# A hybrid FNet and Mamba-2 SSD backbone on eight cores: the log-dt bias goes into the PSUM matmuls, the decay Exp is batched, and half of the YST scalings change engine

## The chip, the cores and the metric

One Trainium2 chip, eight NeuronCores, each with its own requests and latents and no exchange between them. The time is device microseconds of the slowest core.

## What is computed

Two layers, one with a Fourier mixer and one with a bidirectional Mamba-2 SSD mixer, each between layer norms with adaLN modulation. Two groups pass through them: per core four prompts of 256 tokens (unit 0) and one latent of 1024 tokens with a cached state (unit 1). The change lies in the SSD mixer alone:

```python
def _ssd_scan(x, dt, a, bm, cm, init):       # chunks of 128 tokens
    xdt = x * dt                             # 64 heads of 64, 8 groups of heads
    a_cs = cumsum(dt * a)                    # within a chunk
    lmat = tril(exp(a_cs[l] - a_cs[s]))
    y_diag = einsum(cm, bm, lmat, xdt)
    states = einsum(bm, exp(a_cs[-1] - a_cs), xdt)
    ...                                      # states chained over chunks
    y_off = einsum(cm, states_in, exp(a_cs))

def _ssd_mixer(h, ...):
    dt = softplus(dt_raw + dt_bias)
    y = y_f + flip(y_b) + d_skip * xs
    y = rms_norm(y * silu(z), norm_w)
    return y @ w_out, states
```

## The kernel before

Per unit run, in this order, `phase_L`, `phase_F`, `phase_O` (layer 0) and `phase_L`, `phase_S`, `phase_O` (layer 1), with a barrier behind each. Every instruction goes through `Prog.op`, which keeps for each tile the last writer and the readers and sets semaphore waits from them. An instruction also waits for earlier ones of its own engine that write the same tile, except on PE. Engines run in program order. `mm`, `act`, `tt`, `ts`, `cp`, `tr` and `dma` are helpers, so the profile names one line for each of them (L288 matmul, L299 activation, L302 tensor_tensor, L307 tensor_scalar, L291 transpose) and the tiles tell the work apart.

`phase_S` has three parts.

1. The dt tables, eight steps, one per 128 tokens: a 128x128 projection, bias add on DVE into DT, Exp and Ln on ACT (softplus), DAf = dt x A, DAb as bf16, three f32 matmuls for cumulated sums, OFFD, CDEC and WST by Exp, and a last Ln on DT. DT has a slice for each step; DAf, TOTs and NACS are single.
2. For each of eight groups of heads: the in-projection and a five-tap convolution (PC, ACC, XCT, BT, CT), then the scan of 16 iterations (two directions, eight chunks of 128 tokens). In unit 0 a sequence has two chunks, in unit 1 eight; unit 0 starts from a zero state, so its first chunk has no CT matmul and only copies ST; unit 1 loads a state at the start of each direction.
   - `front_a(i)`: POOL makes XDTD; PE makes G into bank 3 and DVE masks it into Gd; then for each of eight heads three matmuls of 128 columns into banks 4 and 5 (the mask, and the cumulated sums from two sides by a broadcast column of DAb); then ACT one Exp for each head, 128x128, with the column of DT (log dt) as bias, into the single tile Lt.
   - `back(i-1)`, issued behind `front_a(i)`: eight matmuls on MT (bank 6), CT on the state Sbf (bank 7), Bt on XDTD (bank 3). DVE updates ST from bank 3, casts it to Sbf, and makes TMP and YA; YA is stored. In unit 0 the final state is transposed and stored too.
   - `front_b(i)`: DVE makes MT from Lt and Gd.
3. The gating stage, eight steps per group: PE projects z (`zproj`, one step ahead), ACT applies Silu (SZ), POOL the skip (TMP), DVE adds twice to YA and makes YG, ACT squares YG for the RMS sum, PE transposes YG, and ACT scales four 128x128 pieces by the norm weight into YST, a single tile, which SP stores.

Of the kernel before, what the change touches and what calls it, by code (L numbers as in the profile page):

```python
# [10 lines left out]
F32 = mybir.dt.float32  # L11
# [175 lines left out]
def build_nc():  # L187
# [54 lines left out]
    def sb(name, shape, dt, at=None):  # L242
        nbytes = int(np.prod(shape[1:])) * (4 if dt == F32 else 2)
        nbytes = (nbytes + 31) // 32 * 32
        if at is None:
            o = off[0]
            off[0] += nbytes
        else:
            o = at
        assert o + nbytes <= 229376, (name, o, nbytes)  # L250
        return nc.alloc_sbuf_tensor_at(name, list(shape), dt, offset=o)
# [35 lines left out]
    def mm(out, lhsT, rhs, start, stop, reads, writes):  # L287
        return P.op("pe", lambda e: e.matmul(out, lhsT=lhsT, rhs=rhs, start=start, stop=stop), reads, writes)  # L288
# [4 lines left out]
    def act(out, in_, func, reads, writes, bias=None, scale=None):  # L293
        kw = {}
        if bias is not None:
            kw["bias"] = bias
        if scale is not None:
            kw["scale"] = scale
        return P.op("act", lambda e: e.activation(out=out, in_=in_, func=func, **kw), reads, writes)  # L299

    def tt(eng, out, in0, in1, op, reads, writes):
        return P.op(eng, lambda e: e.tensor_tensor(out=out, in0=in0, in1=in1, op=op), reads, writes)  # L302
# [297 lines left out]
    def phase_S(unit):  # L600
# [2 lines left out]
        L_ = 1024 // S_  # L603
        NCH = L_ // 128
        wv = ssd_w_in.rearrange("(k p) n -> p k n", p=128)
        DT = sb("DT", [128, NT, 128], F32)
        DAb = sb("DAb", [128, NT, 128], BF16)
        NACS = sb("NACS", [128, 1, 128], F32)
        OFFD = sb("OFFD", [128, NT, 128], F32)
# [46 lines left out]
        for t in range(NT):  # L656
            bk = t % 2
            b2 = 0
            for k in range(16):
                mm(ps[:, bk, 0:128], HT[:, k, t * 128:(t + 1) * 128], vdt[:, k, :], k == 0, k == 15, [("ring", sdt)], [("ps", bk)])  # L660
            tt("dve", DT[:, t, :], ps[:, bk, 0:128], dtb_b[:], ALU.add, ["dtb_b"], [("ps", bk), ("DT", t)])
            act(DT[:, t, :], DT[:, t, :], AF.Exp, [("DT", t)], [("DT", t)])
            act(DT[:, t, :], DT[:, t, :], AF.Ln, [("DT", t), "onesf"], [("DT", t)], bias=onesf[:, 0:1], scale=1.0)
            tt("dve", DAf[b2][:], DT[:, t, :], A_b[:], ALU.mult, [("DT", t), "A_b"], [("DAf", b2)])
            cp("dve", DAb[:, t, :], DAf[b2][:], [("DAf", b2)], [("DAb", t)])
            mm(ps[:, 2, 0:64], tff[:], DAf[b2][:, 0:64], True, True, ["tff", ("DAf", b2)], [("ps", 2)])
            mm(ps[:, 2, 64:128], tbf[:], DAf[b2][:, 64:128], True, True, ["tbf", ("DAf", b2)], [("ps", 2)])
            mm(ps[:, 2, 128:256], onesf[:], DAf[b2][:], True, True, ["onesf", ("DAf", b2)], [("ps", 2)])
            ts("dve", NACS[:, 0, :], ps[:, 2, 0:128], -1.0, None, ALU.mult, None, [], [("ps", 2), ("NACS", 0)])
            cp("dve", TOTs[b2][:], ps[:, 2, 128:256], [], [("ps", 2), ("TOT", b2)])  # L670
            act(OFFD[:, t, :], NACS[:, 0, :], AF.Exp, [("NACS", 0)], [("OFFD", t)], scale=-1.0)
            act(CDEC[:, t, :], TOTs[b2][:], AF.Exp, [("TOT", b2)], [("CDEC", t)])
            tt("dve", WST[:, t, :], TOTs[b2][:], NACS[:, 0, :], ALU.add, [("TOT", b2), ("NACS", 0)], [("WST", t)])
            act(WST[:, t, :], WST[:, t, :], AF.Exp, [("WST", t)], [("WST", t)])
            tt("dve", WST[:, t, :], WST[:, t, :], DT[:, t, :], ALU.mult, [("WST", t), ("DT", t)], [("WST", t)])
            act(DT[:, t, :], DT[:, t, :], AF.Ln, [("DT", t), ("WST", t)], [("DT", t)])
        TAB = [("DT", t) for t in range(NT)] + [("WST", t) for t in range(NT)]
        pv = ps[:, 2, :].bitcast(BF16)
        pre_xs = [None]
        for g in range(8):  # L680
# [60 lines left out]
            def front_a(i):  # L741
                d, sq, ch, first, last = iters[i]
                p = i % 2
                t = sq * NCH + ch
                T_d, neg_d, mask_d = (tfb, negf, maskf) if d == 0 else (tbb, negb, maskb)
                Tk, nk, mk = ("tfb", "negf", "maskf") if d == 0 else ("tbb", "negb", "maskb")
                nT_d, nTk = (ntfb, "ntfb") if d == 0 else (ntbb, "ntbb")
                c0 = d * 64 + g * 8
                dtv = DT[:, t, c0:c0 + 8].unsqueeze(2).to_broadcast([128, 8, 64])
                wsv = WST[:, t, c0:c0 + 8].unsqueeze(2).to_broadcast([128, 8, 64])  # L750
                xs3 = XS[:, t, :].rearrange("p (h q) -> p h q", h=8)
                tt("pool", XDTD[p][:].rearrange("p (h q) -> p h q", h=8), xs3, wsv, ALU.mult, ["XS", ("WST", t)], [("XDTD", p)])
                mm(ps[:, 3, 0:128], BT[:, t * 128:(t + 1) * 128], CT[:, t * 128:(t + 1) * 128], True, True, ["BT", "CT"], [("ps", 3)])
                tt("dve", Gd[p][:], ps[:, 3, 0:128], mask_d[:], ALU.mult, [mk], [("ps", 3), ("Gd", p)])
                for hb in range(2):
                    bk = 4 + hb
                    for hh in range(4):
                        col = c0 + hb * 4 + hh
                        dab = DAb[:, t, col:col + 1].to_broadcast([128, 128])
                        mm(ps[:, bk, hh * 128:(hh + 1) * 128], identb[:], neg_d[:], True, False, ["identb", nk], [("ps", bk)])  # L760
                        mm(ps[:, bk, hh * 128:(hh + 1) * 128], dab, T_d[:], False, False, [("DAb", t), Tk], [("ps", bk)])
                        mm(ps[:, bk, hh * 128:(hh + 1) * 128], nT_d[:], dab, False, True, [("DAb", t), nTk], [("ps", bk)])
                for hb in range(2):
                    bk = 4 + hb
                    for hh in range(4):
                        col = c0 + hb * 4 + hh
                        hl = hb * 4 + hh
                        act(Lt[:, hl * 128:(hl + 1) * 128], ps[:, bk, hh * 128:(hh + 1) * 128], AF.Exp,
                            [("DT", t)], [("ps", bk), "Lt"], bias=DT[:, t, col:col + 1], scale=1.0)

            def front_b(i):
                p = i % 2
# [70 lines left out]
            for t in range(NT):  # L843
                p = t % 2
                ya = YA[p]
                yk = ("YA", p)
                bkz = t % 2
                act(SZ[p][:], ps[:, bkz, :], AF.Silu, [], [("ps", bkz), ("SZ", p)])
                if t + 1 < NT:
                    zproj(t + 1)  # L850
                tt("pool", TMP[:].rearrange("p (h q) -> p h q", h=8), XS[:, t, :].rearrange("p (h q) -> p h q", h=8),
                   dsk_b[:, g * 8:(g + 1) * 8].unsqueeze(2).to_broadcast([128, 8, 64]), ALU.mult, ["XS", "dsk_b"], ["TMP"])
                tt("dve", ya[:], ya[:], YFLs[p][:], ALU.add, [yk, YFLk[p]], [yk])
                tt("dve", ya[:], ya[:], TMP[:], ALU.add, [yk, "TMP"], [yk])
                tt("dve", YG[p][:], ya[:], SZ[p][:], ALU.mult, [yk, ("SZ", p)], [("YG", p)])
                if t + 2 < NT:
                    dma("sp", ya[:], yfs[(t + 2) * 128:(t + 3) * 128, :], [("yfs", 0, t + 2)], [yk])
                    dma("sp", YFLs[p][:], yfs2[(t + 2) * 128:(t + 3) * 128, :], [("yfs", 1, t + 2)], [YFLk[p]])
                P.op("act", lambda e, t=t, g=g, p=p: e.activation(out=SZ[p][:], in_=YG[p][:], func=AF.Square, accum_out=SSQ[:, t, g:g + 1]),
                     [("YG", p)], [("SZ", p), ("SSQ", t, g)])  # L860
                bkt = 6 + p
                pvt = ps[:, bkt, :].bitcast(BF16)
                for c in range(4):
                    tr(pvt[:, c * 128:(c + 1) * 128], YG[p][:, c * 128:(c + 1) * 128], identb[:], [("YG", p), "identb"], [("ps", bkt)])
                for c in range(4):
                    act(YST[p][:, c, :], pvt[:, c * 128:(c + 1) * 128], AF.Copy, ["nrw"], [("ps", bkt), ("YST", 0)],
                        scale=nrw[:, g * 4 + c:g * 4 + c + 1])
                dma("sp", ysc.rearrange("(c p) t -> p c t", p=128)[:, g * 4:(g + 1) * 4, t * 128:(t + 1) * 128], YST[p][:],
                    [("YST", 0)], [("ysc", g, t)])
        P.op("dve", lambda e: e.reduce_sum(out=RMSR[:], in_=SSQ[:], axis=mybir.AxisListType.X),  # L870
# [111 lines left out]
```

How the kernel before makes its waits and increments, by code:

```python
        def run(e, eng):  # L123
            waited = {}
            def wait(semkey, val):
                if waited.get(semkey, 0) >= val:
                    return
                waited[semkey] = val
                s = dsems[semkey] if isinstance(semkey, tuple) else sems[semkey]
                eng.wait_ge(s, val)
            for o in self.ops[e]:
                need = {}
                for d in o.deps:
                    if need.get(d.sem, 0) < d.val:
                        need[d.sem] = d.val
                if o.dma and o.prev_same_sem is not None:
                    p = o.prev_same_sem
                    if need.get(p.sem, 0) < p.val:
                        need[p.sem] = p.val
                for k, v in need.items():
                    wait(k, v)
                ins = o.fn(eng)
                if o.dma:
                    ins.then_inc(dsems[o.sem], 16)
                elif o.needed:
                    ins.then_inc(sems[e], 1)
            if e == "sp":
                for k, v in final_waits:
                    wait(k, v)
```

## Time and profile before

| | us |
|---|---|
| median of the 2 runs | 7023.5 (6889.72 and 7157.28) |
| profiled execution | 6720.6 |
| its span, slowest core | 6718.8 |
| other cores | 6663.6 to 6714.8 |
| busy: PE, DVE, ACT, POOL | 4592.6, 2858.5, 1975.1, 696.2 |

Busy time is the sum over an engine's instructions; matmuls are pipelined, so PE's is more than the time it needs. In a row of a timeline the first number is the start in microseconds from the span's start, the second the duration; square brackets give the idle time of the engine just before, and what ended it.

### The profile page before, as it was taken

The numbers are of one execution on the slowest core, as the hardware profiler recorded it, in microseconds if no ns is written. First come the engines' busy times: TensorE is split into PE (matmuls) and PEld (weight loads), VectorE is DVE, ScalarE is ACT, GpSimd is POOL, SyncE is SP. The second block draws the span as 40 slices with busy tenths as digits, with TensorE's granted clock in tenths as the row PEclk, the third lists the DMA queues.
The fourth block names the chain that finished last, engine by engine and source line by source line (L and its number), as shares of the span: only waits on it lengthen the run. The fifth ranks groups of instructions, "written<-read, shape, count | busy, mean of one in ns | idle before, by whom it ended". The sixth has DMA issues, their size and how long they took to land.

```text
span 6718.8 us, 88138 instructions; the slowest of 8 cores (6663.6 to 6718.8 us)
## 1 busy us (share of the span) xinstructions
PE 4592.6 (68%) x30304; PEld 2638.1 (39%) x30304; DVE 2858.5 (43%) x4357; ACT 1975.1 (29%) x4193; POOL 696.2 (10%) x662
## 2 busy tenths in 40 slices
PE   1139998546767777668549989892667666667685
PEld 1124444234444445444223333341344444444442
DVE  0032113555555455553541111137456565555535
ACT  0031110145444445550130000103344444444411
POOL 1100000001111111110000000000111111111100
PEclk9999998858888888889769999895788888888887
DMA  9965546124344444427256656750443333443262
GB/s 141 144 112 75 75 59 135 31 31 95 86 76 90 87 92 91 92 76 140 76 158 131 129 123 130 151 95 0 61 82 78 80 67 71 80 83 73 64 139 75
DMA packets 797255, 617.27 MB, mean 92 GB/s; under 512 B 158096, under 2 KB 708240, under 8 KB 790672
## 3 DMA queue, kind: packets, MB, share of 16 engines
q0 software_dynamic: 500000, 269.50, 32.1%
q1 hardware_dynamic: 296816, 342.13, 16.2%
q8 instruction: 249, 4.08, 0.3%
q14 instruction: 190, 1.56, 0.1%
HBM read 746.82 MB, written 134.22 MB: 131 GB/s over the span
## 4 chain that ended last, share of the span: by engine, by line
PE 42%; DVE 21%; DMA 15%; ACT 13%; issue 8%; DVEq 1%; ACTq 0%; SPq 0%; POOL 0%; POOLq 0%
PE ps L288 40%; DVE ACC L310 7%; DMA ring<-w_ada 5%; ACT Lt L299 5%; DMA ring<-fno_w_in 3%; ACT YST L299 2%; DMA ysc<-YST 2%; PE ps L291 2%; ACT PC L315 2%; DVE X L302 2%; DVE Lst L393 1%; DVE Ost L563 1%; DVE ST L302 1%; DVE ACC L307 1%; ACT XCT L299 1%
## 5 line engine op out<-in xcount | busy, mean ns | idle before, releaser
L288 PE MATMUL ps<-HT,ring 128*128 128x512 bf16 x7168 | 1670.8, 397 | 132.3 <-DMA ring<-fno_w_in 132.3
L288 PEld LDWEIGHTS ps<-HT,ring 128*128 128x128 bf16 x7168 | 724.4, 102 | 1039.1 <-issue 279.4
L288 PE MATMUL ps<-ring,YTH 128*128 128x512 bf16 x4096 | 902.2, 384 | 53.9 <-DMA ring<-fno_w_out 24.1
L299 ACT ACTIVATE Lt<-ps,DT 128x128 bf16<-128x128 f32 x2048 | 752.0, 367 | 462.7 <-DVE MT L302 263.7
L288 PEld LDWEIGHTS ps<-ring,YTH 128*128 128x128 bf16 x4096 | 403.4, 99 | 552.0 <-issue 81.4
L316 DVE CAST AA<-ps 128x512 bf16<-128x512 f32 x256 | 156.0, 682 | 1040.0 <-PE ps L288 1040.0
L288 PE MATMUL ps<-ring,HT 128*128 128x256 bf16 (+1 forms) x4352 | 525.5, 284 | 35.5 <-DMA ring<-ssd_w_in 35.5
L310 DVE SCALAR_TENSOR_TENSOR ACC<-PC,cvw,ACC 128x1024 f32<-128x1024 f32 x384 | 493.1, 1284 | 41.9 <-DVE ACC L310 1.8
L288 PEld LDWEIGHTS ps<-ring,HT 128*128 128x128 bf16 x4352 | 440.8, 104 | 100.2 <-issue 40.1
L302 POOL TENSOR_TENSOR XDTD<-XS,WST 128x512 bf16<-128x512 bf16 x256 | 266.1, 1042 | 1167.1 <-PE ps L288 1141.2
L291 PE MATMUL ps<-identb,xn 128*128 128x128 bf16 x512 | 59.7, 308 | 451.2 <-ACT xn L299 445.4
L299 ACT ACT_TABLE_LOAD x44 | 56.5, 1283 | 1029.9 <-DVE Omv L565 497.2
L315 ACT CAST UT<-ps 128x512 bf16<-128x512 f32 x128 | 74.9, 585 | 888.9 <-PE ps L288 888.9
L288 PE MATMUL ps<-negf,identb 128*128 128x128 bf16 x1024 | 248.3, 262 | 83.4 <-ACT Lt L299 82.8
L307 DVE TENSOR_SCALAR ACC<-PC,cvw,cvb 128x1024 f32<-128x1024 f32 x96 | 79.2, 825 | 520.7 <-ACT PC L315 520.7
L288 PE MATMUL ps<-CT,BT 128*128 128x128 bf16 x256 | 60.9, 238 | 321.0 <-ACT CT L299 162.0
L288 PE MATMUL ps<-negb,identb 128*128 128x128 bf16 x1024 | 221.6, 244 | 76.8 <-ACT Lt L299 75.4
L288 PE MATMUL ps<-scT,ring 128*128 128x2 bf16 x1536 | 47.6, 165 | 318.7 <-DMA ring<-w_ada 294.4
L285 POOL DMA_DIRECT2D ring<-ssd_w_in x98 | 112.8, 1152 | 1402.3 <-PE ps L288 987.2
L288 PE MATMUL ps<-DAb,ntfb 128*128 128x128 bf16 x1024 | 252.8, 266 | 0.0
L288 PE MATMUL ps<-tfb,DAb 128*128 128x128 bf16 x1024 | 251.8, 265 | 0.0
L302 DVE TENSOR_TENSOR MT<-Lt,Gd 128x1024 bf16<-128x1024 bf16 x256 | 176.2, 688 | 164.3 <-ACT Lt L299 163.7
(120 smaller groups left out, 6310.1 us busy)
## 6 DMA issues: line engine op xcount, KB each, us to landing
ring<-fno_w_in POOLq DMA_DIRECT2D x64, 1024.0 KB, 12.5
ring<-ssd_w_in POOLq DMA_DIRECT2D x64, 1024.0 KB, 9.3
yfs<-YA SPq DMA_DIRECT2D x256, 256.0 KB, 2.0
ring<-c_dft SPq DMA_DIRECT2D x64, 1024.0 KB, 7.6
ring<-w_ada POOLq DMA_DIRECT2D x48, 1024.0 KB, 27.8
ring<-fno_w_out POOLq DMA_DIRECT2D x32, 1024.0 KB, 10.2
YTH<-ysc SPq DMA_DIRECT2D x32, 1024.0 KB, 14.5
YA<-yfs SPq DMA_DIRECT2D x128, 256.0 KB, 2.9
```

Source lines behind the costliest of these rows:

```text
L285: return P.op(q, lambda e: e.dma_start(out=out, in_=in_), reads, writes, dma=True)
L288: return P.op("pe", lambda e: e.matmul(out, lhsT=lhsT, rhs=rhs, start=start, stop=stop), reads, writes)
L291: return P.op("pe", lambda e: e.transpose(out, in_, ident), reads, writes)
L299: return P.op("act", lambda e: e.activation(out=out, in_=in_, func=func, **kw), reads, writes)
L302: return P.op(eng, lambda e: e.tensor_tensor(out=out, in0=in0, in1=in1, op=op), reads, writes)
L307: return P.op(eng, lambda e: e.tensor_scalar(out=out, in0=in0, scalar1=s1, scalar2=s2, op0=op0, op1=op1), reads, writes)
L310: return P.op("dve", lambda e: e.scalar_tensor_tensor(out=out, in0=in0, scalar=scalar, in1=in1, op0=op0, op1=op1), reads, writes)
L315: return P.op("act", lambda e: e.copy(out=out, in_=in_), reads, writes)
L316: return P.op(eng, lambda e: e.tensor_copy(out=out, in_=in_), reads, writes)
L393: P.op("dve", lambda e, c=c, S=S, x_ap=x_ap: e.bn_stats(out=S["st6"][:, c, :], in_=x_ap[:, c * 512:(c + 1) * 512]), [xk], [(kk, "st6")])
L563: P.op("dve", lambda e, c=c, S=S, x_ap=x_ap: e.bn_stats(out=S["st6"][:, c, :], in_=x_ap[:, c * 512:(c + 1) * 512]), [xk], [(kk, "st6")])
```

## The change

Exp(x + log dt) took log dt as a bias on ACT, one instruction per head. Now log dt is split into two bf16 tables, LDH (rounded) and LDL (the rest), and two more matmuls per head add them to PSUM through the identity. One Exp then serves four heads, a whole bank. DT, with a slice per step, becomes the single tile DTt, which the dt steps share; three DVE instructions per step write LDH and LDL. In the gating stage pieces 2 and 3 of YST are made by DVE. An unused view is removed.

```diff
@@ -603,7 +603,9 @@
         L_ = 1024 // S_
         NCH = L_ // 128
         wv = ssd_w_in.rearrange("(k p) n -> p k n", p=128)
-        DT = sb("DT", [128, NT, 128], F32)
+        LDH = sb("LDH", [128, NT, 128], BF16)
+        LDL = sb("LDL", [128, NT, 128], BF16)
+        DTt = sb("DTt", [128, 128], F32)
         DAb = sb("DAb", [128, NT, 128], BF16)
         NACS = sb("NACS", [128, 1, 128], F32)
         OFFD = sb("OFFD", [128, NT, 128], F32)
@@ -658,10 +660,10 @@
             b2 = 0
             for k in range(16):
                 mm(ps[:, bk, 0:128], HT[:, k, t * 128:(t + 1) * 128], vdt[:, k, :], k == 0, k == 15, [("ring", sdt)], [("ps", bk)])
-            tt("dve", DT[:, t, :], ps[:, bk, 0:128], dtb_b[:], ALU.add, ["dtb_b"], [("ps", bk), ("DT", t)])
-            act(DT[:, t, :], DT[:, t, :], AF.Exp, [("DT", t)], [("DT", t)])
-            act(DT[:, t, :], DT[:, t, :], AF.Ln, [("DT", t), "onesf"], [("DT", t)], bias=onesf[:, 0:1], scale=1.0)
-            tt("dve", DAf[b2][:], DT[:, t, :], A_b[:], ALU.mult, [("DT", t), "A_b"], [("DAf", b2)])
+            tt("dve", DTt[:], ps[:, bk, 0:128], dtb_b[:], ALU.add, ["dtb_b"], [("ps", bk), "DTt"])
+            act(DTt[:], DTt[:], AF.Exp, ["DTt"], ["DTt"])
+            act(DTt[:], DTt[:], AF.Ln, ["DTt", "onesf"], ["DTt"], bias=onesf[:, 0:1], scale=1.0)
+            tt("dve", DAf[b2][:], DTt[:], A_b[:], ALU.mult, ["DTt", "A_b"], [("DAf", b2)])
             cp("dve", DAb[:, t, :], DAf[b2][:], [("DAf", b2)], [("DAb", t)])
             mm(ps[:, 2, 0:64], tff[:], DAf[b2][:, 0:64], True, True, ["tff", ("DAf", b2)], [("ps", 2)])
             mm(ps[:, 2, 64:128], tbf[:], DAf[b2][:, 64:128], True, True, ["tbf", ("DAf", b2)], [("ps", 2)])
@@ -672,9 +674,11 @@
             act(CDEC[:, t, :], TOTs[b2][:], AF.Exp, [("TOT", b2)], [("CDEC", t)])
             tt("dve", WST[:, t, :], TOTs[b2][:], NACS[:, 0, :], ALU.add, [("TOT", b2), ("NACS", 0)], [("WST", t)])
             act(WST[:, t, :], WST[:, t, :], AF.Exp, [("WST", t)], [("WST", t)])
-            tt("dve", WST[:, t, :], WST[:, t, :], DT[:, t, :], ALU.mult, [("WST", t), ("DT", t)], [("WST", t)])
-            act(DT[:, t, :], DT[:, t, :], AF.Ln, [("DT", t), ("WST", t)], [("DT", t)])
-        TAB = [("DT", t) for t in range(NT)] + [("WST", t) for t in range(NT)]
+            tt("dve", WST[:, t, :], WST[:, t, :], DTt[:], ALU.mult, [("WST", t), "DTt"], [("WST", t)])
+            act(DTt[:], DTt[:], AF.Ln, ["DTt", ("WST", t)], ["DTt"])
+            cp("dve", LDH[:, t, :], DTt[:], ["DTt"], [("LDH", t)])
+            tt("dve", DTt[:], DTt[:], LDH[:, t, :], ALU.subtract, ["DTt", ("LDH", t)], ["DTt"])
+            cp("dve", LDL[:, t, :], DTt[:], ["DTt"], [("LDL", t)])
         pv = ps[:, 2, :].bitcast(BF16)
         pre_xs = [None]
         for g in range(8):
@@ -746,7 +750,6 @@
                 Tk, nk, mk = ("tfb", "negf", "maskf") if d == 0 else ("tbb", "negb", "maskb")
                 nT_d, nTk = (ntfb, "ntfb") if d == 0 else (ntbb, "ntbb")
                 c0 = d * 64 + g * 8
-                dtv = DT[:, t, c0:c0 + 8].unsqueeze(2).to_broadcast([128, 8, 64])
                 wsv = WST[:, t, c0:c0 + 8].unsqueeze(2).to_broadcast([128, 8, 64])
                 xs3 = XS[:, t, :].rearrange("p (h q) -> p h q", h=8)
                 tt("pool", XDTD[p][:].rearrange("p (h q) -> p h q", h=8), xs3, wsv, ALU.mult, ["XS", ("WST", t)], [("XDTD", p)])
@@ -759,14 +762,14 @@
                         dab = DAb[:, t, col:col + 1].to_broadcast([128, 128])
                         mm(ps[:, bk, hh * 128:(hh + 1) * 128], identb[:], neg_d[:], True, False, ["identb", nk], [("ps", bk)])
                         mm(ps[:, bk, hh * 128:(hh + 1) * 128], dab, T_d[:], False, False, [("DAb", t), Tk], [("ps", bk)])
-                        mm(ps[:, bk, hh * 128:(hh + 1) * 128], nT_d[:], dab, False, True, [("DAb", t), nTk], [("ps", bk)])
+                        mm(ps[:, bk, hh * 128:(hh + 1) * 128], nT_d[:], dab, False, False, [("DAb", t), nTk], [("ps", bk)])
+                        mm(ps[:, bk, hh * 128:(hh + 1) * 128], identb[:], LDH[:, t, col:col + 1].to_broadcast([128, 128]), False, False,
+                           ["identb", ("LDH", t)], [("ps", bk)])
+                        mm(ps[:, bk, hh * 128:(hh + 1) * 128], identb[:], LDL[:, t, col:col + 1].to_broadcast([128, 128]), False, True,
+                           ["identb", ("LDL", t)], [("ps", bk)])
                 for hb in range(2):
                     bk = 4 + hb
-                    for hh in range(4):
-                        col = c0 + hb * 4 + hh
-                        hl = hb * 4 + hh
-                        act(Lt[:, hl * 128:(hl + 1) * 128], ps[:, bk, hh * 128:(hh + 1) * 128], AF.Exp,
-                            [("DT", t)], [("ps", bk), "Lt"], bias=DT[:, t, col:col + 1], scale=1.0)
+                    act(Lt[:, hb * 512:(hb + 1) * 512], ps[:, bk, :], AF.Exp, [], [("ps", bk), "Lt"])
 
             def front_b(i):
                 p = i % 2
@@ -863,8 +866,12 @@
                 for c in range(4):
                     tr(pvt[:, c * 128:(c + 1) * 128], YG[p][:, c * 128:(c + 1) * 128], identb[:], [("YG", p), "identb"], [("ps", bkt)])
                 for c in range(4):
-                    act(YST[p][:, c, :], pvt[:, c * 128:(c + 1) * 128], AF.Copy, ["nrw"], [("ps", bkt), ("YST", 0)],
-                        scale=nrw[:, g * 4 + c:g * 4 + c + 1])
+                    if c < 2:
+                        act(YST[p][:, c, :], pvt[:, c * 128:(c + 1) * 128], AF.Copy, ["nrw"], [("ps", bkt), ("YST", 0)],
+                            scale=nrw[:, g * 4 + c:g * 4 + c + 1])
+                    else:
+                        ts("dve", YST[p][:, c, :], pvt[:, c * 128:(c + 1) * 128], nrw[:, g * 4 + c:g * 4 + c + 1], None, ALU.mult, None,
+                           ["nrw"], [("ps", bkt), ("YST", 0)])
                 dma("sp", ysc.rearrange("(c p) t -> p c t", p=128)[:, g * 4:(g + 1) * 4, t * 128:(t + 1) * 128], YST[p][:],
                     [("YST", 0)], [("ysc", g, t)])
         P.op("dve", lambda e: e.reduce_sum(out=RMSR[:], in_=SSQ[:], axis=mybir.AxisListType.X),
```

## Rows read from the trace of the kernel before

**Rows 1.** Groups of instructions: line, engine, shapes, count | busy us, mean ns | idle

```profile
L299 ACT ACTIVATE Lt<-ps,DT 128x128 bf16<-128x128 f32 x2048 | 752.0, 367 | 462.7 <-DVE MT L302 263.7 <-PE ps L288 11.4 <-ACT Lt L299 6.1
...
L307 DVE TENSOR_SCALAR HT<-ps,modT 128x128 bf16<-128x128 bf16 x256 | 88.0, 344 | 24.9 <-issue 0.3 <-DVE HT L307 0.2
...
L299 ACT ACTIVATE SZ<-ps 128x512 bf16<-128x512 f32 x128 | 75.5, 590 | 0.2
```

**Rows 2.** Timeline, one iteration of the scan, unit 1, upper clock

```profile
5063.63 0.69 DVE L302 TENSOR_TENSOR MT<-Lt,Gd 128x1024 bf16<-128x1024 bf16 x1
...
5064.41 3.64 ACT L299 ACTIVATE Lt<-ps,DT 128x128 bf16<-128x128 f32 x8 [0.89 <-DVE MT L302]
...
5064.47 0.39 PE L288 MATMUL ps<-XS,MT 128*128 128x64 bf16 x8
...
5065.40 0.69 DVE L302 TENSOR_TENSOR ST<-ST,ps 128x512 f32<-128x512 f32 x1 [0.28 <-PE ps L288]
...
5066.36 0.22 PE L288 MATMUL ps<-negf,identb 128*128 128x128 bf16 x1
...
5066.97 0.22 PE L288 MATMUL ps<-DAb,ntfb 128*128 128x128 bf16 x1
...
5067.54 0.69 DVE L302 TENSOR_TENSOR YA<-ps,TMPy 128x512 f32<-128x512 f32 x1 [0.17 <-DVE TMPy L302]
...
5068.15 0.69 DVE L302 TENSOR_TENSOR MT<-Lt,Gd 128x1024 bf16<-128x1024 bf16 x1
```

**Rows 3.** MT in the first scan of unit 0 and the last of unit 1

```profile
L302 DVE TENSOR_TENSOR MT<-Lt,Gd x16: 681/692/694, 1554.4 to 1623.8; 128x1024 bf16<-128x1024 bf16 x16
...
L302 DVE TENSOR_TENSOR MT<-Lt,Gd x16: 681/682/694, 6256.7 to 6337.4; 128x1024 bf16<-128x1024 bf16 x16
```

**Rows 4.** Stretches (PE, PEld, DVE, ACT, POOL; clock; DMA): scan 0, scan 1, gating

```profile
1935.00:2016.00 81.00, 53.27 (x580) 41.68 (x579) 49.30 (x87) 52.63 (x137) 14.59 (x14) 0.79 0.21 73
...
5031.00:5121.00 90.00, 57.35 (x577) 42.66 (x575) 64.53 (x114) 48.29 (x129) 14.59 (x14) 0.75 0.14 48
...
5123.00:5158.00 35.00, 28.36 (x264) 23.97 (x262) 16.46 (x23) 20.27 (x51) 9.64 (x9) 0.99 0.57 146
```

**Rows 5.** Timeline, scan of unit 1, lower clock

```profile
5069.24 0.64 PE L288 MATMUL ps<-XS,MT 128*128 128x64 bf16 x8
...
5070.84 0.69 DVE L302 TENSOR_TENSOR ST<-ST,ps 128x512 f32<-128x512 f32 x1 [1.20 <-PE ps L288]
...
5072.07 0.31 PE L288 MATMUL ps<-negb,identb 128*128 128x128 bf16 x1
...
5073.99 0.31 PE L288 MATMUL ps<-negb,identb 128*128 128x128 bf16 x1
```

**Rows 6.** Timeline, scan of unit 0

```profile
1570.45 0.69 DVE L302 TENSOR_TENSOR ST<-ST,ps 128x512 f32<-128x512 f32 x1 [0.94 <-PE ps L288]
...
1571.81 0.22 PE L288 MATMUL ps<-negf,identb 128*128 128x128 bf16 x1
...
1573.38 0.39 PE L288 MATMUL ps<-XS,MT 128*128 128x64 bf16 x8
...
1574.12 0.69 DVE L316 COPY ST<-ps 128x512 f32<-128x512 f32 x1 [0.68 <-PE ps L288]
```

**Rows 7.** Timeline, gating stage, unit 1

```profile
5143.27 1.75 ACT L299 ACTIVATE YST<-ps,nrw 128x128 bf16<-128x128 bf16 x4 [0.42 <-DMA ysc<-YST]
...
5145.68 0.69 DVE L302 TENSOR_TENSOR YG<-YA,SZ 128x512 bf16<-128x512 f32 x1 [1.19 <-ACT SZ L299]
...
5147.15 1.74 ACT L299 ACTIVATE YST<-ps,nrw 128x128 bf16<-128x128 bf16 x4
```

**Rows 8.** YG in the first gating stage and the last

```profile
L302 DVE TENSOR_TENSOR YG<-YA,SZ x8: 692/693/1560, 1636.2 to 1665.3; 128x512 bf16<-128x512 f32 x8
...
L302 DVE TENSOR_TENSOR YG<-YA,SZ x8: 692/693/1208, 6350.6 to 6381.7; 128x512 bf16<-128x512 f32 x8
```

**Rows 9.** Timeline, dt tables: Ln of one step and Exp of the next

```profile
1440.84 0.51 ACT L299 ACTIVATE DT<-DT 128x128 f32<-128x128 f32 x2 [0.49 <-DVE WST L302]
```

## The prediction

> **What bounds the kernel now.** I read the page first (busy shares, the forty slices, the costliest groups), then the groups of instructions by form, then the timeline of single iterations of the scan, and last the stretches with their granted clock. The page shows no engine near full for the whole span, so a bound has to be read stage by stage. The change touches only `phase_S`: the dt tables (8 steps per unit), the scan (16 iterations for each of 8 groups, two units: 256), and the gating stage behind each scan (8 steps per group: 128).
>
> *The scan, unit 1.* [rows 1] gives the ACT side: Lt is written by 2048 Exps of 367 ns, eight per iteration. In [rows 2] the reader sees the loop twice over. The eight Exps take 3.64 us (5064.41 to 5068.05), MT starts 0.10 later, runs 0.69, and the next Exps follow 0.09 behind (5063.63 + 0.69 to 5064.41): 3.64 + 0.10 + 0.69 + 0.09 = 4.52 us. That is the loop the change cuts. But DVE makes the same 4.52 us without ACT: MT at 5063.63, eight matmuls on MT at 5064.47, ST add at 5065.40 (it waited 0.28 for PE), then Sbf, TMP, YA without a hole, YA at 5067.54, MT 0.61 later at 5068.15, with no idle time ahead of it. YA's record ends at 5068.23 and MT's begins 0.08 earlier, as DVE's do where the second doesn't need the first, so DVE could not have begun MT sooner either. Both loops end together; removing one leaves the other.
>
> *The scan, unit 0.* Each state lives two iterations, and half of the iterations skip the ST product, TMP and the CT matmul, so DVE has slack and ACT bounds: sixteen MTs from 1554.4 to 1623.8 are 69.4/15 = 4.63 us per iteration [rows 3], near ACT's 4.52.
>
> *TensorE's clock.* The granted clock is 0.79 in a scan of unit 0 and 0.75 in one of unit 1 [rows 4]. With two levels, 1.2 and 2.4 GHz, that is 42% and 50% of the time at the lower. In the gating stage, where PE is busy 28.36 of 35 us, it is 0.99 [rows 4].
>
> **The change, part by part.**
>
> *Exp.* Eight become two of 128x512 from PSUM. Nearest row: SZ, 128x512 from PSUM, 590 ns [rows 1]. Each waits for the one before (same tile), 0.10 as between Lt and MT [rows 2], so 0.59 + 0.10 + 0.59 = 1.3 instead of 3.64. ACT leaves the path in every scan iteration.
>
> *16 more matmuls per iteration* (2 x 8 heads, 128 columns). At the upper clock eleven steps between the first and last matmul of a half take 5066.36 to 5066.97, 55.5 ns each [rows 2]; one operand of these already is a broadcast column, so the new ones should cost the same: 40 in 2.2 us. At the lower clock 18 steps between 5072.07 and 5073.99 are 107 ns each [rows 5]: 40 in 4.3 us. Are they hidden? PE is in order and G(i) waits for ST of iteration i-2, since both use bank 3. So there is a third loop: ST add, G, all bias matmuls, the matmuls on MT and XDTD, ST add.
> Unit 1, upper clock: ST add 0.69, to the first bias matmul 0.27 (5066.09 to 5066.36), 2.2, matmuls up to ST add 0.93 (5064.47 to 5065.40): 4.1 us. Under DVE's 4.52, so hidden; the iteration stays at 4.52.
> Unit 1, lower clock: the last term is 1.60 (5069.24 to 5070.84 [rows 5]): today 0.69 + 0.27 + 24 x 0.107 + 1.60 = 5.13, after it 6.85.
> Unit 0, upper clock, for a pair: the half behind the full update has ST add end to first bias matmul 1571.14 to 1571.81 = 0.67 (the state's transposes lie between), 2.2, and 0.74 from the matmuls on MT to the ST copy (1573.38 to 1574.12) [rows 6], plus 0.69: 4.3. The other half is 4.1 as above. Pair 8.4, 4.2 per iteration, where ACT's is 4.52. PE becomes the bound of unit 0. Lower clock: 4.3 more per pair, about 6.9 per iteration with the longer tail.
>
> *Which clock?* It decides the sign. Today PE in the scan works little at the upper clock (24 short matmuls and the back part in 4.52 us) and the clock falls again and again; where PE works densely it stays up [rows 4]. After the change PE's own stream at the upper clock is 0.9 us longer in a 4.52 (or shorter) iteration, and in unit 0 PE hardly stops. I expect it to stay up once there, and to be low only behind the idle stretches at the start of a group and at state loads: 10% of the time as my value; 0% and today's 42 to 50% are the ends. The Trainium skill ("TensorE: Matmul & The Clock Gate", section "What's actually happening") says that the throttled state is the default and activity releases it; the rows of this case show the same order of stages.
> With 10% low, unit 1: 1/(0.1/6.85 + 0.9/4.52) = 4.68 against 1/(0.5/5.13 + 0.5/4.52) = 4.81 today, -0.13; three intervals per group hang on state loads and not on this (the last group's sixteen MTs take 80.7 us [rows 3], over 15 x 4.81 = 72), so 12 x 8 = 96 intervals, -12 us. Unit 0: 1/(0.1/6.9 + 0.9/4.2) = 4.37 against 4.63, -0.26 x 120 = -31 us. Ends: all at the upper clock, -28 and -52; today's shares, unit 1 5.45 (+0.64 x 96 = +61), unit 0 1/(0.42/6.9 + 0.58/4.2) = 5.03 (+0.40 x 120 = +48).
>
> The Trainium skill (same page, "Back-to-back issue gap") gives 81 ns for a sustained stream of weight load plus 128-column matmul. The row says 55.5 [rows 2]. By that rate 40 would take 3.2 us and each loop about 1.0 us more than in the sum; rival D has a spacing worked out from rows.
>
> *Gating stage.* Two of four YST scalings move from ACT to DVE. They write the same tile, so they still run one after another, and DVE is in order: the next step's two YA adds stand behind them. Today: YST starts 5143.27, then YG 5145.68, YST 5147.15: 3.88 [rows 7]; YG to YST is 1.47. Mean interval of YG 4.16 in the first group, 4.44 in the last [rows 8], 4.39 over all sixteen: the rest is waiting for the single YST tile's store (0.42 in [rows 7]) and for loads. After: YST's two on ACT (1.75/4 each, 0.87), 0.10 to DVE, two of 344 ns (128x128 from PSUM, scalar on DVE [rows 1]) with a 0.10 wait between: 0.44 + 0.27 to the next independent start, add, 0.86 (0.69 + the 0.17 that stands ahead of YA in [rows 2]), add, 0.86, YG, 1.47, YST: 0.87 + 0.06 + 0.44 + 0.27 + 0.86 + 0.86 + 1.47 = 4.83. All of it is one serial chain over ACT and DVE, so it is a floor, +0.44 x 112 = +49 us. If the store's waits come on top, 5.1, +80; if waits for transfers rule anyway, 0. ACT's two saved scalings buy nothing, since SZ ends early and YG waits for the adds.
>
> *dt tables.* DT becomes one tile. Today the next step's add stands before the Ln of this one, and Exp follows Ln at once [rows 9]. After: Ln (ends 0.3 after 1440.84), three DVE operations (cast, subtract, cast) at 0.29 + 0.10, the add 0.28 + 0.10, Exp: 0.10 + 3 x 0.39 + 0.38 = 1.65 later than the Ln's end. 14 steps: +23 us. PE's next matmuls are queued behind these, so it is on the path; hidden it would be 0.
>
> *First iteration.* Twenty bias matmuls of bank 4 come before the first Exp, at the lower clock 2.1 us, about what the shorter Exps return: 0.
>
> **Sum.** -12 - 31 + 49 + 23 = +29 us on the profiled execution's 6720.6 (span 6718.8): 6750, 0.4% slower. The profiled one lies 303 us under the median of the two runs shown (7023.5, from 6889.7 to 7157.3); I put the difference on the median: 7052.
>
> **Rivals.**
> A, the clock stays as it is: the matmuls bind in 42 to 50% of the scan's time. 61 + 48 + 49 + 23 = +181 us, 7204, slower. For: the clock falls today with no long pause of PE; against: PE's share grows. It passes +2% (140 us) from a lower-clock share of about 35% on. Chance 0.15.
> B, transfers rule the gating stage: its +49 falls away: -20, 7003. For: waits on the YST store and the loads are there; against: the serial chain is longer than today's interval with the waits in it. Chance 0.12.
> C, it does what it says: the scan follows DVE in both units at the upper clock. Unit 0's DVE pair without waiting for ACT is 7.3 us or 3.7 per iteration if the matmuls were free: -0.96 x 120 = -115, unit 1 -28, with gating and tables at 0: -143, 6880, the faster side. Against: bank 3 ties G to ST. Chance 0.08.
> D, in a run of 40 weight loads with matmuls the loads don't keep up, and the spacing goes to the middle between the two rows, (55.5 + 107)/2 = 81 ns: 40 take 3.2 us and the loops 5.1 to 5.3. With unit 1 +0.4 x 96 = 38 and unit 0 +0.6 x 120 = 72, with 49 + 23: +182, 7205. Against: runs of twelve hold 55.5 ns to their last matmul. Chance 0.03. This is also where the skill's rate above would lead.
>
> **Numbers.** Forecast 0.62, A 0.15, B 0.12, C 0.08, D 0.03. Its own range: 7000 to 7110. About 2% is what a measurement of this kernel tells from no change. The range over all takes in A's 7204 and most of B and C, and, since the runs shown spread 134 us to each side of their median, goes down to 6840 and up to 7220. Faster by over 2%: the half of C and what the spread gives, 0.08; slower by over 2%: A, D and little more, 0.20; within 2%: 0.72.
>
> **What would show it.** Exp rows of about 0.59 us, two per iteration; MT intervals of 4.5 in unit 1 and 4.2 in unit 0; bias matmuls at 55 ns; ST waiting for PE in unit 0; granted clock over 0.9 in the scan; YG intervals of 4.8 or more, with no idle time ahead of the YA adds; dt steps 1.6 us longer. Wrong: a scan at clock 0.75 (A), YG intervals still at 4.4 (B), MT intervals under 4 (C).

## The result: 1.4% slower, and the profile after

The changed kernel takes 1.0138 times the time of the kernel before (95% interval 1.0119 to 1.0156), about 93 us more, where +29 was forecast. That is within 2%, as forecast, and 7023.5 x 1.0138 = 7120 lies in the range over all (6840 to 7220), just above the forecast's own (7000 to 7110). The median of all executions, taken anew for both kernels, is 6954.9 us against 6893.1. The profiled execution took 6819.4 us against 6720.6. In some executions the clock of a whole die is lower; all comparisons here leave those dies out, and "median core" is the median, over the undisturbed dies, of the median of a die's four cores.

The scan did what the sum said, and better. The gating stage did much worse. Stretches of a scan in unit 0 and in unit 1, as in [rows 4] (the columns are the same):

```profile
1769.00:1839.00 70.00, 53.07 (x825) 46.30 (x823) 47.09 (x86) 24.49 (x40) 14.58 (x14) 0.96 0.25 84
5099.00:5184.00 85.00, 60.52 (x826) 49.99 (x825) 62.61 (x112) 20.39 (x33) 14.59 (x14) 0.90 0.14 51
```

The third column from the right is TensorE's granted clock: 0.96 and 0.90 where it was 0.79 and 0.75, though PE now has 16 matmuls more per iteration. The Exps and the new matmuls, among the costliest groups (answering [rows 1]):

```profile
L288 PE MATMUL ps<-LDH,identb 128*128 128x128 bf16 x2048 | 467.9, 228 | 0.0
...
L299 ACT ACTIVATE Lt<-ps 128x512 bf16<-128x512 f32 x512 | 305.7, 597 | 655.4 <-DVE MT L302 524.9
```

Lt takes 512 instructions of 597 ns instead of 2048 of 367 ns, and ACT now idles 524.9 us in all for MT, twice as long as before. ACT left the path, but its place was not empty. MT in the first scan of unit 0, answering [rows 3], and one of unit 1:

```profile
L302 DVE TENSOR_TENSOR MT<-Lt,Gd x16: 674/681/692, 1578.7 to 1641.9; 128x1024 bf16<-128x1024 bf16 x16
...
L302 DVE TENSOR_TENSOR MT<-Lt,Gd x16: 681/681/691, 5104.1 to 5181.4; 128x1024 bf16<-128x1024 bf16 x16
```

63.2/15 = 4.21 us per iteration instead of 4.63 in unit 0; 77.3 us for the fifteen in unit 1, where the same scan took 79.2 before. All of this was in the forecast to within a few tenths of a microsecond per iteration. The gating stage, one step of it, answering [rows 7]:

```profile
5405.13 1.04 POOL L302 TENSOR_TENSOR TMPy<-XS,dsk_b 128x512 f32<-128x512 bf16 x1 [4.53 <-DVE YA L302]
5405.16 1.56 DVE L302 TENSOR_TENSOR YG<-YA,SZ 128x512 bf16<-128x512 f32 x1 [0.17 <-DVE YA L302]
...
5407.50 0.81 ACT L299 ACTIVATE YST<-ps,nrw 128x128 bf16<-128x128 bf16 x2
5408.20 0.59 ACT L299 ACTIVATE SZ<-ps 128x512 bf16<-128x512 f32 x1
5408.41 0.68 DVE L306 TENSOR_SCALAR YST<-ps,nrw 128x128 bf16<-128x128 bf16 x2 [1.69 <-ACT YST L299]
5409.00 0.68 DVE L302 TENSOR_TENSOR YA<-YA,YFL 128x512 f32<-128x512 f32 x1
...
5409.86 0.69 DVE L302 TENSOR_TENSOR YA<-YA,TMPy 128x512 f32<-128x512 f32 x1 [0.17 <-DVE YA L302]
5410.70 1.04 POOL L302 TENSOR_TENSOR TMPy<-XS,dsk_b 128x512 f32<-128x512 bf16 x1 [4.52 <-DVE YA L302]
5410.80 1.49 DVE L302 TENSOR_TENSOR YG<-YA,SZ 128x512 bf16<-128x512 f32 x1 [0.24 <-PE ps L288]
```

The serial chain that the prediction wrote down stands here link by link: two scalings on ACT, two on DVE, the two YA adds behind them, YG, and YST again. One link is wrong: YG lasts 1.56 and 1.49 us, not 0.69. Each time it starts beside POOL's TMP, which waits for the same YA add: POOL at 5405.13 for 1.04 us, YG 0.03 later, and YG ends 0.55 us after POOL does (0.547 to 0.550 us in all 111 cases of this trace in which POOL began first). Over the whole trace, and in one gating stage of unit 1 (answering [rows 8]):

```profile
L302 DVE TENSOR_TENSOR YG<-YA,SZ x128: 692/1492/1562, 1654.2 to 6477.9; 128x512 bf16<-128x512 f32 x128
...
L302 DVE TENSOR_TENSOR YG<-YA,SZ x8: 692/1492/1560, 5399.6 to 5438.2; 128x512 bf16<-128x512 f32 x8
```

The median YG is 1492 ns, and 38.6/7 = 5.51 us lie between two of them; the mean of all sixteen stages is 5.59, against 4.39 before. The dt steps, answering [rows 9] by the interval of DAf, before and after:

```profile
L302 DVE TENSOR_TENSOR DAf<-DT,A_b x8: 291/292/293, 1436.7 to 1473.8; 128x128 f32<-128x128 f32 x8
```

```profile
L302 DVE TENSOR_TENSOR DAf<-DTt,A_b x8: 292/292/294, 1449.2 to 1498.0; 128x128 f32<-128x128 f32 x8
```

37.1/7 = 5.30 became 48.8/7 = 6.97, +1.67.

**Where the time went**, from the two traces of core 0 (after less before, us):

| stretch | forecast | measured |
|---|---|---|
| scan, unit 0, 120 intervals | -31 | -56 |
| scan, unit 1, 120 intervals | -12 | -20 |
| gating, 112 intervals | +49 | +135 |
| dt tables, 14 steps | +23 | +23 |
| from a scan's end to gating, and from gating to the next scan | 0 | -26 |
| Fourier phase of unit 1, untouched | 0 | +23 |
| the rest, mostly ahead of the first dt step | 0 | +20 |
| span | +29 | +99 |

Core 0 is the slowest core and not the typical one in every row. On the other seven the scan of unit 0 gained 53 to 58 us too, that of unit 1 only 8 to 16, and the gating stage lost 137 to 153. Part of the last rows isn't the change's: a second trace of the kernel before (e8) reaches the first dt step 12 us later than the first one did.

### The profile page after: what moved, and what is told of

Same layout as the page of the kernel before. It is cut to its first block, busy times and chain, and to the rows that moved or that the text cites. A ratio compares the mean times of both kernels' runs of the same rounds, so it can differ in the third digit from the quotient of the medians.

```text
span 6817.8 us, 93343 instructions; the slowest of 8 cores (6776.1 to 6817.8 us)
## 1 busy us (share of the span) xinstructions
PE 4675.2 (69%) x34400; PEld 2775.5 (41%) x34400; DVE 3007.6 (44%) x4661; ACT 1433.1 (21%) x2401; POOL 697.2 (10%) x662
## 4 chain that ended last, share of the span: by engine, by line
PE 49%; DVE 23%; DMA 13%; issue 8%; ACT 5%; DVEq 1%; SPq 0%; ACTq 0%; POOL 0%; POOLq 0%
PE ps L288 47%; DVE ACC L310 7%; DMA ring<-w_ada 5%; DMA ring<-fno_w_in 3%; DVE YG L302 2%; PE ps L291 2%; DVE ST L302 2%; ACT PC L315 2%; DVE X L302 2%; DVE YA L302 1%; DVE Lst L393 1%; DVE Ost L563 1%; DVE ACC L307 1%; DVE MT L302 1%; ACT XCT L299 1%
## 5 line engine op out<-in xcount | busy, mean ns | idle before, releaser
L288 PE MATMUL ps<-LDH,identb 128*128 128x128 bf16 x2048 | 467.9, 228 | 0.0
L288 PE MATMUL ps<-LDL,identb 128*128 128x128 bf16 x2048 | 467.8, 228 | 0.0
L299 ACT ACTIVATE Lt<-ps 128x512 bf16<-128x512 f32 x512 | 305.7, 597 | 655.4 <-DVE MT L302 524.9
L307 DVE TENSOR_SCALAR ACC<-PC,cvw,cvb 128x1024 f32<-128x1024 f32 x96 | 79.2, 825 | 429.4 <-ACT PC L315 429.4
L288 PE MATMUL ps<-DAb,ntfb 128*128 128x128 bf16 x1024 | 239.1, 234 | 0.0
```

The source lines that it names most:

```text
L307: return P.op(eng, lambda e: e.tensor_scalar(out=out, in0=in0, scalar1=s1, scalar2=s2, op0=op0, op1=op1), reads, writes)
```

## Experiments

The theory after the result has two parts. *Gating*: the hand-over of half of YST puts DVE on a serial chain, and on this chain YG always starts beside POOL's TMP and stands still until POOL is done. *Scan*: shorter Exps uncover a loop through PSUM bank 3 in unit 0 and DVE's own chain in unit 1; the new matmuls pay by keeping the clock up. Rivals: YG is longer for another reason; the matmuls or transfers cost the time; the clock rose because iterations are tighter.

Each experiment is compared with the kernel before as it ran beside it, so its median core has three values: 6706 us for e1 to e4, 6721 for e5 to e8, 6724 for e9 and e10. The totals of e6 rest on three executions, those of e8 and e10 on one each.

### e1: TMP waits for YG

```diff
-tt("dve", YG[p][:], ya[:], SZ[p][:], ALU.mult, [yk, ("SZ", p)], [("YG", p)])
+tt("dve", YG[p][:], ya[:], SZ[p][:], ALU.mult, [yk, ("SZ", p), "TMP"], [("YG", p)])
```

> The changed kernel, with one more wait: the skip product TMP of the next gating step, on POOL, also waits for YG, not only for the second YA add. POOL then no longer starts beside YG. Theory 1 (YG stands still while POOL reads SBUF for TMP, 1.49 us instead of 0.69): YG takes 0.69 us, its interval falls from 5.59 to 4.8, which is the serial chain of the prediction; 112 intervals x 0.8 = about 90 us less than the changed kernel, so about as fast as the kernel before. Rival (YG is longer because of the operands' place or the order of DVE behind the YST scalings, POOL is a coincidence): YG stays at 1.49 us and the interval at 5.6.

All YG of core 4, and two of them with POOL's TMP between:

```profile
L302 DVE TENSOR_TENSOR YG<-YA,SZ x128: 691/692/694, 1649.4 to 6394.5; 128x512 bf16<-128x512 f32 x128
```

```profile
5379.52 0.69 DVE L302 TENSOR_TENSOR YG<-YA,SZ 128x512 bf16<-128x512 f32 x1 [0.24 <-PE ps L288]
5380.35 1.04 POOL L302 TENSOR_TENSOR TMPy<-XS,dsk_b 128x512 f32<-128x512 bf16 x1 [3.72 <-DVE YG L302]
...
5384.28 0.69 DVE L302 TENSOR_TENSOR YG<-YA,SZ 128x512 bf16<-128x512 f32 x1 [0.24 <-DVE YA L302]
```

Not one YG of 128 is longer than 0.694 us, and the mean interval is 4.86 in unit 0 and 4.92 in unit 1: the chain of the prediction gave 4.83. The median core takes 6723 us against 6706 of the kernel before, ratio 1.002, 1.1% below the changed kernel's 1.014 (76 us; 90 were expected). One added wait takes off most of the change's cost. The rival is out: operands and order are the same here.

### e2 and e3: the YST half undone, and alone

e2 is the changed kernel with the four scalings on ACT; e3 is the kernel before with this edit and no other:

```diff
+if c < 2:
     act(YST[p][:, c, :], ..., AF.Copy, ...)
+else:
+    ts("dve", YST[p][:, c, :], ..., ALU.mult, ...)
```

> The changed kernel with all four YST scalings on ACT again; the Exp batching, the log-dt matmuls and the dt tables stay. Theory 1 (the gating stage alone costs 134 us, the scan gives back 75 to 85, the dt tables cost 23): YG interval back to 4.39, YG at 0.69 us in nearly all steps, total 134 us below the changed kernel, 0.99 to 0.995 of the kernel before. Rival (the matmuls or a DMA effect cost the time): the total stays over 1.005 of the kernel before.

> The kernel before with nothing but YST pieces 2 and 3 on DVE. Theory 1: YG interval 5.5 to 5.6, YG 1.49 us, total +134 us, ratio 1.02 to the kernel before, granted clock in the scan as before (0.75 to 0.80). Rival: the cost needs the changed scan, ratio under 1.01.

YG in e3 (core 0), and in e2 (core 4):

```profile
L302 DVE TENSOR_TENSOR YG<-YA,SZ x128: 692/1492/1561, 1643.7 to 6522.1; 128x512 bf16<-128x512 f32 x128
```

```profile
L302 DVE TENSOR_TENSOR YG<-YA,SZ x128: 691/693/1562, 1640.1 to 6305.7; 128x512 bf16<-128x512 f32 x128
```

e3: intervals of 5.60 and 5.64, median core 6846 against 6706, +140 us, ratio 1.021. e2: intervals of 4.28 and 4.27 on core 4, 6656 against 6706, ratio 0.9925. So the edit of YST costs 2.1% by itself, with the old scan or with the new one, and without it the change is a gain of 0.7%.

### e4: more work on PE and nothing else

The kernel before, with two more matmuls per head that add zero:

```diff
+ZC = sb("ZC", [128, 16], BF16)        # zeros
 mm(..., nT_d[:], dab, False, False, ...)
+mm(..., identb[:], ZC[:, hh:hh + 1].to_broadcast([128, 128]), False, False, ...)
+mm(..., identb[:], ZC[:, hh:hh + 1].to_broadcast([128, 128]), False, True, ...)
```

> The kernel before with two more matmuls per head in the scan, the identity by a broadcast column of zeros, so nothing in the sums changes and the Exps stay as they were, eight per iteration with the bias. Only PE has more to do. Theory 1 (more work on PE keeps TensorE's clock at 2.4 GHz): granted clock in the scan over 0.9, MT intervals 4.52 in both units with hardly any longer ones, so the kernel with MORE work is faster than before by 20 to 50 us, ratio 0.993 to 0.997. Rival (the clock rose because of the shorter Exps, or the matmuls cost their time): clock as before, iterations of 5 us and longer, ratio over 1.01.

The two stretches of the scan, core 0:

```profile
1743.00:1819.00 76.00, 51.49 (x801) 45.49 (x814) 47.66 (x85) 51.76 (x136) 14.58 (x14) 0.97 0.23 78
5029.00:5116.00 87.00, 58.40 (x798) 48.14 (x812) 63.56 (x112) 48.27 (x129) 14.59 (x14) 0.93 0.14 50
```

4096 matmuls more, and the clock goes from 0.79 and 0.75 to 0.97 and 0.93, with the Exps as long as ever. The mean MT interval falls from 4.67 to 4.56 in unit 0 and from 5.35 to 5.19 in unit 1, 32 us in all on core 0 and 17 to 21 on the other seven. In unit 1 the intervals are still not the 4.52 expected: on core 0 only 48 of 120 are near it, and the median is 4.83. The whole kernel gains less than expected: median core 6700 against 6706, ratio 0.999, which isn't clear of no change. So the direction of the scan's part holds; that it would show in the total as 20 to 50 us does not.

### e10: batched Exps without the new matmuls

The changed kernel without LDH and LDL in PSUM, the matmul on nT_d closing each group.

> The changed kernel with the batched Exps but without all 16 new matmuls per iteration: log dt is left out of the decay, so the output is wrong in the scan's part; it prices the matmuls. Theory 1 (the matmuls are what holds TensorE's clock up, the short Exps alone don't): granted clock in the scan falls back to 0.8 or under and unit 1 shows intervals over 4.52 again, in unit 0 steady ones of 3.7 and some of 4 and more. Rival (the clock rose because iterations are tighter): clock in the scan stays at 0.95 or more, all unit 1 intervals at 4.50.

```profile
1740.00:1802.00 62.00, 39.76 (x573) 33.07 (x582) 47.36 (x87) 25.08 (x41) 14.59 (x14) 0.97 0.27 95
5012.00:5097.00 85.00, 51.81 (x567) 40.84 (x576) 63.40 (x113) 20.71 (x34) 14.59 (x14) 0.80 0.14 51
```

Each theory is right in one unit. In unit 1 the clock falls back to 0.76 to 0.85 over the eight scans, with intervals of 4.7 to 5.1 among those of 4.50: there the matmuls hold the clock. In unit 0 it stays at 0.89 to 0.97 without them, with iterations of 3.45 and 3.82 us: there tighter iterations are enough.

The theory said more, that the new matmuls pay, and that is not so in the changed kernel. Without them the eight scans of unit 1 take 614 to 624 us per core, with them 621 to 627: at a clock of 0.80 they are no longer than at 0.90. The scans of unit 0 take 439 to 448 us without and 505 with, so the matmuls cost 61 us there. The median core is 6730 against 6724, ratio 1.001 where the changed kernel has 1.014. They are the price of the batched Exp, and the clock doesn't pay it back.

### e5 and e6: the loop through bank 3

```diff
-mm(ps[:, 3, 0:128], BT[...], CT[...], True, True, ["BT", "CT"], [("ps", 3)])
+mm(ps[:, p, 0:128], BT[...], CT[...], True, True, ["BT", "CT"], [("ps", p)])
```

> The changed kernel with G in PSUM banks 0 and 1, taken in turn, instead of bank 3, so that PE need not wait for the ST update before it makes the next G and the 40 bias matmuls. Theory 1 (unit 0's scan is bound by the loop ST, G, 40 matmuls, ST through bank 3): unit 0's MT interval falls from 4.21 to DVE's 3.7, unit 1's stays at 4.50 (DVE binds there), 120 x 0.5 = 60 us less than the changed kernel, ratio about 1.004 to the kernel before. Rival (ACT or PE's own time binds): interval in unit 0 stays at 4.2, total unchanged at 1.013.

e6 drops the LDL matmul of each head instead.

> The changed kernel without the eight LDL matmuls per iteration: the low part of log dt is left out of the decay, so the output is a little less exact; everything else stays. Theory 1 (each of the 16 new matmuls costs 55 ns on unit 0's loop and nothing in unit 1): unit 0's MT interval falls by 8 x 0.055 = 0.44 to 3.77, unit 1's steady interval stays at 4.50. If the clock falls again with less work on PE, some intervals are longer and the granted clock is under 0.887. Rival (the matmuls are hidden): no change in unit 0.

MT in the second scan of unit 0, e5 and e6:

```profile
L302 DVE TENSOR_TENSOR MT<-Lt,Gd x16: 674/680/691, 1774.3 to 1833.9; 128x1024 bf16<-128x1024 bf16 x16
```

```profile
L302 DVE TENSOR_TENSOR MT<-Lt,Gd x16: 674/680/693, 1754.2 to 1810.6; 128x1024 bf16<-128x1024 bf16 x16
```

e6: 56.4/15 = 3.76, forecast 3.77; eight matmuls at 55 ns are 0.44 of an interval of 4.21, to the last hundredth. The matmuls are on unit 0's path, and the rival that they are hidden is out. In unit 1 the mean is 5.13 against 5.18, the steady interval 4.50. e5: 59.6/15 = 3.97, not 3.7. Of the two kinds of interval the 4.31 fell to 3.83 and the 4.12 stayed. There the transposes of the final state seem still to tie PE to ST, so that I had moved one of two ties; no run takes them away, and the reading rests on the timeline of e5 (here core 3), which shows them waiting:

```profile
1804.68 0.63 PE L291 MATMUL ps<-identf,ST 128*128 128x128 f32 x4 [0.94 <-DVE ST L302]
```

Unit 1 gained too, 4.99 against 5.18, at the start of each direction, which was not expected. Median core 6756 against 6721, ratio 1.005, as expected, but by luck in part: 28 us of the gain come from unit 0, where 60 were forecast, and 23 from unit 1. e6: 6746, ratio 1.004.

### e7 and e9: what the readings are worth together

e7 is e2 with the edits of e1 and e5, two tiles for YST (the second in MT0's place), and the next dt step's projection and bias add ahead of this step's last Ln. e9 adds one line:

```diff
-cp("dve", Sbf[(i + 1) % 2][:], ST[:], ["ST"], [("Sbf", (i + 1) % 2)])
+cp("act", Sbf[(i + 1) % 2][:], ST[:], ["ST"], [("Sbf", (i + 1) % 2)])
```

> The changed kernel with all four YST scalings on ACT, YST alternating between two tiles (the second in MT0's place, free in that stage), TMP waiting for YG, G in banks 0 and 1, and the dt steps with two tiles for dt (the second in TMP's place), the next step's projection and bias add ahead of this step's last Ln. Theory 1: gating interval 3.85 instead of 4.28 (no wait for the store; waits for the loads of YA and YFL stay), 112 x 0.4 = 45 us; scan of unit 0 60 us; dt steps 1.4 us shorter, 20 us: about 125 us below the kernel with the scalings on ACT alone (6656 for the median core), about 6535, ratio 0.975 to the kernel before. Rival (transfers of YA and YFL are what ends last in the gating stage): interval stays at 4.2, ratio 0.981.

> The combined kernel with one more edit: the cast of ST to Sbf goes from DVE to ACT, which the shorter Exps have left idle. Theory 1 (unit 1's scan is now bound by DVE's own chain of 4.50 us, of which the cast takes 0.50): unit 1's steady MT interval falls to about 4.0, 100 intervals x 0.5 = 50 us; unit 0's intervals that hold a cast fall a little; median core about 6495, ratio 0.967 to the kernel before. Rival (the hand-over to ACT and back through the CT matmul takes the cast's place): interval stays at 4.4 to 4.5, total unchanged at 0.974.

e7: gating intervals 3.89 and 3.88, unit 0's scan at 3.97, median core 6548 against 6721, ratio 0.974, as expected; the dt steps take 5.45 instead of 6.95. Here is one scan of unit 1 in it:

```profile
L302 DVE TENSOR_TENSOR MT<-Lt,Gd x16: 680/681/693, 4933.8 to 5008.9; 128x1024 bf16<-128x1024 bf16 x16
```

75.1 us for fifteen intervals, 68.2 without the first. MTs two to sixteen of a scan of unit 1 in e9, 60.1 us for the same fourteen:

```profile
L302 DVE TENSOR_TENSOR MT<-Lt,Gd x15: 680/681/682, 4919.2 to 4979.3; 128x1024 bf16<-128x1024 bf16 x15
```

Steady intervals in unit 1 go from 4.50 to 3.83, more than the 0.50 us of the cast. The timelines of e7 and e9 show why:

```profile
4960.46 0.69 DVE L302 TENSOR_TENSOR ST<-ST,ps 128x512 f32<-128x512 f32 x1 [0.28 <-PE ps L288]
4961.25 0.58 DVE L316 CAST Sbf<-ST 128x512 bf16<-128x512 f32 x1
4961.74 0.68 DVE L302 TENSOR_TENSOR TMPy<-ps,OFFD 128x512 f32<-128x512 f32 x1
```

```profile
4940.09 0.69 DVE L302 TENSOR_TENSOR ST<-ST,ps 128x512 f32<-128x512 f32 x1 [0.28 <-PE ps L288]
4940.70 0.68 DVE L302 TENSOR_TENSOR TMPy<-ps,OFFD 128x512 f32<-128x512 f32 x1
```

From the ST add to TMP it was 1.28 us and is 0.61, since TMP doesn't need the add's result and the cast did: 0.67 less, all of the gain. Both show as well that the loop isn't DVE's alone: the ST add waits 0.28 us for PE. Unit 0's mean goes from 3.97 to 3.63. Median core 6431 against 6724: ratio 0.957, better than the 0.967 expected (by the slowest cores 0.949, interval 0.920 to 0.979). This version beats both kernels. It shows what the batched Exp is for: not ACT's time in the scan, which was covered by DVE's, but an idle ACT to which DVE's work can go.

### e8: the kernel before once more

> The kernel before, unchanged, for a second trace. The Fourier phase of unit 1, which the change doesn't touch, took 794 to 797 us in the trace of before and 827 in that of the changed kernel. If this differs from run to run, it is 800 to 830 here too; if it belongs to the changed program, it is 793 to 800 again.

The Fourier phase of unit 1, from its first AA to its last, takes 794 to 800 us on the eight cores in the first trace of the kernel before and 799 to 814 in this one, so neither of the two answers expected is right: it varies by some 10 us between traces of one kernel. In e3 it takes 798 to 805 and in e4 797 to 815. With the changed scan it takes 819 to 827 in the trace of after and 809 to 834 in all later ones, leaving out one die of e7. More work on PE isn't what makes it longer: e4 has the 4096 matmuls and stays with the kernel before, e10 is without them and takes 820 to 834. The phase is written the same in all of them. Its wait for the loads of fno_w_in grew by 22 us (107.7 to 129.8, core 0); why they land later stays open, and with it some 20 us of the change's 93.

## Why the prediction came out as it did

- *Two loops of 4.52 us in unit 1; ACT's goes, DVE's stays.* Right: the steady interval is 4.50, and e9 shows whose it is, but for the 0.28 us in which DVE waits for PE.
- *Unit 0 goes to 4.2 on PE's loop through bank 3.* Right: 4.21; e6 prices the matmul term exactly, e5 half of the tie.
- *Exp 0.59 + 0.10 + 0.59, matmuls 55.5 ns.* Right: 597 ns, two in 1.29 us. Rival D fell: 224 of the changed kernel's 256 runs of 40 go at 55.8 ns a step to their end. The Trainium skill's 81 ns ("TensorE: Matmul & The Clock Gate", "Back-to-back issue gap") is not what this stream needs.
- *The clock stays up, 10% low.* The direction was right and A is out; e4 shows that matmuls alone raise the clock, and e10's unit 0 that with shorter iterations it stays up without them. In size it held in unit 0 (0.96, 8% of the time low) and not in unit 1 (0.90, 20%). The scan still gained 76 us instead of 43 (63 to 71 on the other cores), since the low time lies where it costs little, at a group's start and at state loads; e10's unit 1, at 0.80, is no longer. My term priced a low tenth in every interval; the steady intervals of the trace have none.
- *Gating, a serial chain of 4.83.* The chain was right (e1: 4.86 to 4.92) and the step that failed is its YG link, taken at 0.69 from [rows 7]. It is 1.49 when it starts beside POOL's TMP. The row that says so stood ahead of the prediction: the third figure in [rows 8], 1560, is the longest YG of the stage, the first step, the one in which YG followed the add at once. In the kernel before YG nearly always waited for SZ, and POOL was done by then. I read the median and let the maximum pass. The other links were each within 0.12 us of their terms (the first hand-over took 0.10, for which the sum had 0.06). The term was +49 and is +135.
- *"ACT's two saved scalings buy nothing, since YG waits for the adds."* Right, and this is the same fact: an early SZ is what lets YG collide.
- *dt tables +23.* Right, 1.67 per step against 1.65.
- *First iteration 0.* Off by 26 us over 30 passages between the stages. Over the 14 from gating to the next scan, as medians of the cores, it takes 1119 us before, 1130 in e4, 1086 in e10 and 1096 after. So the new matmuls cost 10 us, 0.75 a passage and not 2.1, and the shorter Exps give 33, 2.4 a passage.
- The missed +86 in gating, less 33 more in the scan and 26 in the passages, plus about 43 in stretches the change doesn't touch, is the 70 us between +29 and core 0's +99. The verdict, within 2%, held by luck: without the errors of the other sign it would have been +158 us, 2.4%.

## To carry to other kernels

Before work is moved to an engine, write down what will start together with what once the wait ahead of it is gone; where DVE and POOL will run at once on SBUF operands, look for the slow cases in the maximum of a group and not in its median. A busy share doesn't tell a bound: an engine at the bound may share it to the hundredth with another, and then the gain comes only when work is moved from the second into the room made on the first. And if TensorE's granted clock is under 1 in a stage, more matmuls may raise it, but a higher clock is worth only what the stage's bound takes from it: in e4 17 to 32 us of the scans and nothing clear in the total, in the changed kernel nothing, against 61 us that the matmuls cost.

## What the hardware showed that I had not expected

- DVE's YG (two inputs in SBUF, 0.69 us alone) takes 1.49 to 1.56 us when POOL's multiply of 1.04 us starts up to 0.1 us ahead of it, and ends 0.55 us after POOL. It isn't peculiar to YG: in e9 YA adds with both inputs in SBUF that begin beside POOL's TMP take up to 1.48 us. A DVE instruction with one of its two inputs in PSUM isn't held; in the kernel before, with POOL's XDTD already at work (the 64 of this kind take 682 to 685 ns):

```profile
1570.49 1.04 POOL L302 TENSOR_TENSOR XDTD<-XS,WST 128x512 bf16<-128x512 bf16 x1 [4.35 <-PE ps L288]
...
1571.06 0.68 DVE L302 TENSOR_TENSOR TMPy<-ps,OFFD 128x512 f32<-128x512 f32 x1
```

The Trainium skill has this rule ("SBUF — State Buffer", "Who interferes with whom"): a DVE instruction with two SBUF inputs contends with a GpSimd instruction that reads SBUF, and the later one blocks. The trace agrees, with 0.80 to 0.87 us of standing still. With the 1560 ns of [rows 8] it would have given, as an estimate before the run, 49 + 112 x 0.87 = +146 us for gating; +135 was measured.
- The cast of ST to Sbf, whose one input is in SBUF, is slowed too: it takes 427 ns in the 35 cases of the kernel before in which POOL isn't at work, and 573 ns in the median (up to 857) of the 157 that begin beside XDTD.
- 4096 matmuls that add zero raised the granted clock of unit 1's scan from 0.75 to 0.93 and shortened the scans of both units by 17 to 32 us in all (e4).
